# Hybrid decoder layer on eight cores: paired transfers for two more kinds of weights, and rows spaced apart in memory

## The diff under test

The tables in memory from which the weights are loaded are laid out anew, and the transfers of three kinds of units are merged. A table row of 8 KB is followed by 512 bytes of padding (a pitch of 8704 bytes). The lora row of 672 floats (2688 bytes) is padded to 704 floats, and the row of constants to a multiple of 64 floats. Padding isn't transferred. The units dv, dqk and uq now come in pairs: 4 dv in 2 transfers and 8 dqk in 4, of 1024 KB each; 3 uq in one of two units (6 KB rows) and one single. The slots and the order of use stay the same.

```diff
-PITCH = PAIR
+PITCHES = {PAIR: PAIR + 128, C_DQ: -(-C_DQ // 64) * 64}
...
         _pair = [(_kind, _k) for _k in range(_n, min(_n + 2, _hi))]
-        GROUPS.append([[_u] for _u in _pair] if _kind in ("dv", "dqk", "uq") else [_pair])
+        GROUPS.append([_pair])
...
-    t = np.zeros((P, CONST_W), np.float32)
+    t = np.zeros((P, -(-CONST_W // 64) * 64), np.float32)
...
-                    sp.dma_start(cst[:, :], a["const"]).then_inc(cst_in, 16)
+                    sp.dma_start(cst[:, :], a["const"][:, 0:CONST_W]).then_inc(cst_in, 16)
...
-                    row = np.zeros((P, PITCH if width == PAIR else width), np.float32)
+                    row = np.zeros((P, PITCHES.get(width, width)), np.float32)
                     row[:, 0:width] = np.concatenate([rows_of(u, x_t) for u in transfer], axis=1)
```

## What the kernel has to compute

```python
def hybrid_layer(x, w_in, b_gate, g_q_a, w_uq, g_kv_a, w_ukv, w_o_mla, w_o_dil,
                 w_out, ln1_g, ln1_b, w_ff1, w_ff2, ln2_g, ln2_b):
    B, S, D = x.shape
    proj = x @ w_in
    q_a, kv_a, k_r, qkv_d, gates = jnp.split(proj, SPLITS, axis=-1)
    y_a = mla_attention(q_a, kv_a, k_r, g_q_a, w_uq, g_kv_a, w_ukv) @ w_o_mla
    qkv_d = qkv_d.reshape(B, S, 3, DIL_HEADS, DIL_HEAD_DIM)
    o_b = dilated_attention(qkv_d[:, :, 0], qkv_d[:, :, 1], qkv_d[:, :, 2])
    y_b = o_b.reshape(B, S, DIL_WIDTH) @ w_o_dil
    g = jax.nn.sigmoid(gates.reshape(B, S, N_BRANCH, D) + b_gate)
    mixed = (g[:, :, 0] * y_a + g[:, :, 1] * y_b) @ w_out
    h = layer_norm(ALPHA * x + mixed, ln1_g, ln1_b)
    f = jnp.square(jax.nn.relu(h @ w_ff1)) @ w_ff2
    return layer_norm(ALPHA * h + f, ln2_g, ln2_b)
```

## The kernel as it stood

| | |
|---|---|
| time, median of 3 | 208.4 us (208.35 to 208.82) |
| the profiled execution's own time | 208.63 us |
| its span, slowest core (core 7) | 206.8 us |
| spans of the 8 cores | 204.7 to 206.8 us |
| TensorE matmul busy | 192.1 us, 93% |
| VectorE, ScalarE, GpSimd busy | 69.0, 74.1, 17.8 us |
| main load queue, share of 16 DMA engines | 92.9%, 64.20 MB in 12128 packets |
| 1024 KB transfers, 8 KB rows | 48 |
| 512 KB transfers, 4 KB rows | 14 |
| 384 KB transfers, 3 KB rows (uq) | 3 |
| chain that ended last: TensorE, DMA, SyncE's queue | 62%, 22%, 5% |

### Its profile

One profiled execution on the slowest core, in us unless ns is written; L12 is line 12 of the kernel. 1 busy time (PEld: TensorE's weight loads), 2 busy tenths in 40 slices (PEclk: granted clock), 3 DMA queues, 4 the chain that ended last, 5 costly groups with the idle time before them and its releaser, 6 DMA issues.

```text
span 206.8 us, 2653 instructions; the slowest of 8 cores (204.7 to 206.8 us)
## 1 busy us (share of the span) xinstructions
PE 192.1 (93%) x1043; PEld 109.2 (53%) x1043; DVE 69.0 (33%) x136; ACT 74.1 (36%) x145; POOL 17.8 (9%) x29
## 2 busy tenths in 40 slices
PE   4999999999999998999999998979999999999570
PEld 1799888899998656633334345423333333333120
DVE  1498464946667222524323323053000000000013
ACT  5477569667373129404234184040121111000000
POOL 1021700000550040400000000000000000000000
PEclk9999999999999999999999999999999999999998
DMA  6999999999999999999999999999999999999601
GB/s 165 259 295 325 324 338 333 308 330 328 322 353 350 341 350 336 330 352 331 334 344 342 339 334 345 330 347 322 361 326 334 353 326 344 342 347 329 243 13 51
DMA packets 12446, 64.52 MB, mean 312 GB/s; under 512 B 1545, under 2 KB 1929, under 8 KB 6290
## 3 DMA queue, kind: packets, MB, share of 16 engines
q1 hardware_dynamic: 12128, 64.20, 92.9%
q10 hardware_dynamic: 306, 0.15, 0.3%
HBM read 64.09 MB, written 0.26 MB: 311 GB/s over the span
## 4 chain that ended last, share of the span: by engine, by line
PE 62%; DMA 22%; SPq 5%; ACT 4%; DVE 3%; issue 2%; DVEq 0%; ACTq 0%
PE bank L952 26%; DMA raw_loads<-in_w 22%; PE bank L908 20%; SPq L418 4%; PE bank L1096 3%; PE bank L903 3%; PE bank L1106 2%; PE bank L1120 1%; PE bank L1162 1%; ACT kv_then_probabilities L575 1%; PE bank L1090 1%; ACT L575 1%; DVE weight_parts L690 1%; PE bank L1198 1%; PE bank L1141 1%
## 5 line engine op out<-in xcount | busy, mean ns | idle before, releaser
L908 PE MATMUL bank<-weight_parts,x_t 128*128 128x288 f32 (+1 forms) x168 | 31.7, 345 | 0.2 <-DVE weight_parts L690 0.2
L690 DVE TENSOR_TENSOR weight_parts<-raw_loads,weight_parts 128x1024 fp32r<-128x1024 f32 (+2 forms) x25 | 27.4, 1111 | 13.6 <-ACT weight_parts L491 13.2
L908 PEld LDWEIGHTS bank<-weight_parts,x_t 128*128 128x128 f32 x168 | 28.2, 197 | 3.3 <-DVE weight_parts L690 0.5
L491 ACT ACTIVATE weight_parts<-raw_loads 128x1024 fp32r<-128x1024 f32 (+2 forms) x25 | 23.1, 940 | 10.1 <-DMA raw_loads<-in_w 4.2
L821 DVE BATCH_NORM_STATS2 bn_statistics<-bank 128x6 f32<-128x512 f32 x2 | 1.4, 699 | 64.6 <-PE bank L952 64.6
L908 PE MATMUL bank<-x_t,weight_parts 128*128 128x384 f32 x96 | 18.1, 336 | 0.0
L908 PEld LDWEIGHTS bank<-x_t,weight_parts 128*128 128x128 f32 x96 | 17.0, 188 | 0.7
L952 PE MATMUL bank<-raw_loads,x_own 128*64 128x512 f32 x64 | 16.1, 608 | 0.0
L952 PE MATMUL bank<-raw_loads,h_t 128*64 128x512 f32 x72 | 16.0, 593 | 0.0
L952 PE MATMUL bank<-raw_loads,hidden_t 128*64 128x512 f32 x56 | 13.0, 597 | 2.5 <-DMA raw_loads<-in_w 2.4
L609 ACT ACTIVATE deviation<-deviation,eps 128x1 f32<-128x1 f32 x2 | 0.6, 294 | 38.0 <-DVE deviation L828 38.0
(11 more groups left out here) (176 smaller groups left out, 246.4 us busy)
## 6 DMA issues: line engine op xcount, KB each, us to landing
raw_loads<-in_w SPq DMA_DIRECT2D x28, 1024.0 KB, 24.2
late_raw_loads_of_ring<-in_w SPq DMA_DIRECT2D x12, 1024.0 KB, 28.1
raw_loads<-in_w SPq DMA_DIRECT2D x12, 512.0 KB, 17.5
late_raw_loads_of_x<-in_w SPq DMA_DIRECT2D x4, 1024.0 KB, 22.7
raw_loads<-in_xw SPq DMA_DIRECT2D x8, 336.0 KB, 8.9
raw_loads<-in_xw SPq DMA_DIRECT2D x8, 256.0 KB, 8.6
late_raw_loads_of_values<-in_w SPq DMA_DIRECT2D x2, 1024.0 KB, 25.1
late_raw_loads_of_keys<-in_w SPq DMA_DIRECT2D x2, 1024.0 KB, 27.7
```

The costliest lines, as they stand in the source:

```text
L491: ins = nc.scalar.activation(high, src, copy)
L690: nc.vector.tensor_tensor(dst, src, high.bitcast(F32), ALU.subtract).then_inc(signal, 1)
L908: ins = nc.tensor.matmul(out_, stationary(s), moving(m), start=first and n == 0, stop=last and n == 2)
```

## Measured

Slower: a run takes 2.4% more time than it did.

The kernel became slower. The median went from 209.14 to 215.03 us, and the ratio is 1.0239, with a 95% interval of 1.0185 to 1.0293. The profiled execution took 212.37 us, and its spans are 206.0 to 210.6 us (core 2 is the slowest), where before they were 204.7 to 206.8 us. In some executions of either kernel the cores of one die run at a clearly lower clock and the time is some per cent longer; the medians have these executions in them, and the ratios and the ranges of times leave them out.

A forecast was written before the change was run, and what follows sets the result against it. Load stream and TensorE were taken to pace the kernel almost level. A value start 1.9 us later minus 2.4 us of end waits gave -0.5 us, with a slightly earlier pair -0.6 us: 207.8 us, range 206.4 to 209.3.

The forecast's parts named there:

- The place: First dilated value unit: in a pair it is signalled only when both units have landed, so TensorE starts 1.9 us later.
- The size of the wait: Before the value matmuls: pair lands at 24.95 us, splits take 1.07 and 1.24, TensorE starts about 27.3, 1.9 us later.
- that delay fits into the 2.4 us of waits at the end and costs nothing: From first values to kernel end: with the stream unchanged, the 1.9 us later start is absorbed by TensorE's final waits.
- the slack that was booked: At the end, TensorE waits twice for the load stream, 1.55 and 0.86 us, 2.4 us together.
- The faster stream: Load stream: if over 1% faster, TensorE sets the end and the kernel gains 0.6 us.
- The other side: Load stream: spacing makes reads 1.5% less efficient, last landing 2.9 us later, 211.3 us; slower by over 0.3%: chance 0.21.

The follow-up runs named there:

- the first comparison: The full change against the kernel before, as first measured: median 209.14 to 215.03 us, ratio 1.0239 (1.0185 to 1.0293).
- the second: The full change measured again, against the kernel before on another chip: ratio 1.0115 (1.0065 to 1.0164), times 213.9 to 215.3 us.

## Review

### Why the prediction was wrong

Forecast were 207.8 us against 208.4, slightly faster, with 206.4 to 209.3 as the range; measured was a loss of 2.4% (interval 1.9 to 2.9%), with times of 212.4 to 215.3 us.

**The main cause.** Merging the first two dilated value units into one transfer leaves TensorE idle for 1.5 to 3.7 us (before: under 1.2) just as it has used up the low-rank weights. On five of eight cores the granted clock falls from 2.4 to 1.2 GHz in that gap or within 1.2 us behind it, and the 72 matmuls behind it take 18.2 to 19.1 us instead of 16.6. The slack at the end of the kernel absorbed the wait but not the slow work: on the slowest core 3.04 us of later start stand against 3.11 recovered, and 2.48 us at these matmuls plus 1.24 at the first 8 MLP matmuls, where the clock was low a second time, make up the 3.7 us by which it ended later. That the change caused the second fall isn't shown. That one merger, made alone in the kernel before, brought a ratio of 1.0065 (1.0018 to 1.0112), the fallen clock on six cores with it. The changed kernel with three useless matmuls in the gap, landing as late as ever, kept the clock on seven cores and was level with the kernel before: 0.9974 (0.9934 to 1.0014), where all pairs merged with the memory layout left as it was, on the same chip, gave 1.0078 (1.0040 to 1.0115), and the full change, on another chip, 1.0115 (1.0065 to 1.0164). With the first pair split again and the rest of the change kept, the values started earlier and the loss was gone as well, 0.9969 (0.9933 to 1.0004), though four cores still lost clock. It takes the late start and the slow work together.

**The place was right.** The prediction said that pairing has a price at the first value unit, because a unit is signalled only with its whole transfer. The Trainium skill ("DMA: Bandwidth & Descriptors", Why a DMA increments its semaphore by 16 and not by 1) states that only the full count means that all data has landed; the trace agrees, as ScalarE starts on the first unit 1.5 to 3.5 us later on each of the eight cores when its transfer brings the second unit too.

**The size of the wait was too small.** The step was: the pair lands where the second unit had landed, at 24.95 us, and TensorE starts at 27.3, 1.9 us late. Measured on the same core it started at 28.98 (3.54 us late) and on the slowest at 28.48. ScalarE's start on the pair was at 25.3 to 26.6 us on the eight cores, mean 25.94, where its start on the second unit had been 24.6 to 25.9, mean 25.17. So that start was 0.8 us later on average, 1.66 us on the core that the prediction read. The two splits cost what had been booked, 1.06 and 1.24 us. It isn't shown that a merged landing as such comes later than the second of two single ones: on another chip ScalarE's mean start on the pair was 26.14 us with only the pairing changed, and on the second single unit 26.63 us with only the memory layout changed.

**The step that failed was "that delay fits into the 2.4 us of waits at the end and costs nothing".** It took a delayed TensorE to be a TensorE that works at the same pace afterwards. The term left out was the clock, at 2.48 us on the slowest core, about as much as all of the slack that was booked, with 1.24 us more at the first MLP matmuls. Taken by itself, the slack was real, and larger than the 2.4 us read from the waits (3.11 recovered): with the three useless matmuls in the gap the value matmuls started at 28.5 to 30.2 us, on seven cores at full clock, and no loss was measured. In the changed kernel the waits at the end were gone on every core, and of the 3.04 and 2.48 us lost at the values and 1.24 at the first MLP matmuls the slowest got 3.11 back.

**The faster stream was no help.** The prediction counted on more than 1% and booked 0.6 us. The rate from 25 to 45 us did rise, from 326 to 343 GB/s on core 7, and its last stage thinned out sooner: 102 against 172 GB/s from 194 to 196 us. But TensorE was by then behind the stream. The rise came with the pairing and not with the spacing: on one and the same chip that stretch had 328 to 336 GB/s with the pairing alone and 328 to 338 with the full change and three useless matmuls in the gap. Where nearly all loads are 8 KB rows (60 to 180 us) the first comparison had 339 or 340 GB/s on every core with the rows spaced or not, and with the spacing and alignment alone the kernel's ratio was 1.0014 (0.9976 to 1.0052).

**The other side was named for the wrong reason.** The way to a loss that was priced was a less efficient stream. It was 211.3 us, 1.1 us under the fastest execution measured, but the mechanism wasn't there. That the figure came near was luck.

**What stays open.** The first comparison showed 2.4%, the second 1.15%; in the second the kernel before was itself slower (212.1 against 209.1 us), and the cause of that was not looked into. How far the other seven mergers share in the loss of the full change stays open too: with them and without the first, no loss was measured. The second fall of the clock, near 140 us at the step from the first norm to the MLP, is in the kernel before as well (cores 0 and 1, which took 3.15 and 3.40 us for 8 matmuls, the others 1.94). After the change it was on four cores. Over all profiled executions it was on 2 of 8 cores in each of the two kernels without a merged pair of these kinds, and on 4 of 8 in each of the six with one; with one execution each, that the change made it more frequent isn't shown. It matters to the size of the loss: in the four profiled executions with the first pair merged and nothing in the gap, the slowest core had lost clock at both places, and the cores that lost it only at the values took 207.7 to 209.5 us, and those that lost it at both 208.8 to 212.7.

### What to carry to other kernels

A merged transfer delays its first part to the landing of its last. Look for the one place where an engine consumes the stream as it lands, and keep the first transfer there small; the Trainium skill ("Perfetto Trace Analysis", DMA Optimizations) says that splitting transfers into smaller chunks may let some work start sooner, and here that held with full DMA queues: with the first pair split again and all other mergers kept, the value matmuls started at 26.2 to 28.4 us instead of the 28.5 to 30.2 us that the full change with three useless matmuls in the gap had on the same chip, and the ratio to the kernel before was 0.9969 (0.9933 to 1.0004). When a change adds a gap ahead of TensorE, book the gap and, beside it, some work behind it at half the clock (here 1.6 to 2.9 us), before setting both against slack further down. Where such a gap can't be avoided, a few matmuls on zeros inside it may keep the clock. Here they ended before the data was there; what they cost when they don't was not measured.

### What the runs showed of the hardware

- On the slowest core a single idle gap of TensorE amid dense work was followed by a granted clock of 0.50 from 27 until near 34 us, with TensorE at work again from 28.48. On four other cores it fell only after TensorE was at work again, on core 7 at 30 us with matmuls since 28.98. The typical price was 1.6 us on 72 matmuls (18.23 instead of 16.64), 2.48 and 2.91 us at most (19.12, 19.53).
- The length of the gap doesn't decide it alone. With the first pair split again, gaps of 1.97 and 2.07 us lost the clock; with the pairing alone a core with 3.08 us kept it, and with the first pair merged alone one with 2.81 us did.
- Single and paired transfers, with and without 512 bytes between the rows, moved mostly 320 to 350 GB/s. The spacing of rows made no difference that could be measured, neither to the time nor to the rate from 60 to 180 us (339 or 340 GB/s on each core).
